# Input projections of a state-space layer as seven-product block multiplications

### What does this kernel compute?

```python
pc = hc @ w_in[layer][:, :OFF_CF]
xb_c = jax.nn.silu(dwconv_centred(pc[..., :XB_CH], conv_w[layer][:, :XB_CH], conv_b[layer][:XB_CH]))
...
p = h @ w_in[layer]
xl = jax.nn.silu(dwconv_centred(p[..., :XB_CH], conv_w[layer][:, :XB_CH], conv_b[layer][:XB_CH]))
cl = jax.nn.silu(dwconv_centred(p[..., OFF_CF:OFF_Z], conv_w[layer][:, XB_CH:], conv_b[layer][XB_CH:]))
...
y_f = ssd_scan(xs, dtl[:, :, 0], a[0], bf, cf, hf_ctx)
y_b = ssd_scan(xs[:, ::-1], dtl[:, ::-1, 1], a[1], bb[:, ::-1], cb[:, ::-1], hb_ctx)[:, ::-1]
y = y_f + y_b + d_skip[layer].astype(jnp.float32)[:, None] * xs.astype(jnp.float32)
...
z = p[..., OFF_Z:OFF_F]
y_ssd = rmsnorm(y * jax.nn.silu(z), ssd_norm_w[layer]) @ w_ssd_out[layer]
```

### What does the change do?

The eight channel tiles of a group are made in four pairs. For a pair, the two tiles, the two halves of the 1024 inputs, and alternate blocks of 128 tokens make a 2 by 2 by 2 block multiplication, done with seven products (p1 to p7) of four products each, on 384 columns (pairs 0 to 2) or 256 columns (pair 3). GpSimd makes four sums of weight quarters per pair (s1 to s4), DVE makes four sums of token quarters once, and the partial results are put together in SBUF tiles `raw`: ACT takes four quarters of each pair out of PSUM, DVE adds three. The centre tap and the other taps then read `raw` in SBUF. A pair's tiles are handled odd one first. The first `z` tile is cut into four pieces, three of them between the products of pair 3. The loops over the groups on ACT, DVE, POOL and the DMA queue are written out. `gate_yT` keeps one group; the first three groups' y goes to DRAM and is read back during the last group, since the token sums lie in its place.

The core of the diff:

```diff
...
+    STATE_AT = FREE + 2 * SLOT_BYTES + (ALLT + TT) * GW * 4
+    area = Area(STATE_AT, STATE_AT + TT * GW * 4)
+    w_sum = [area(f"w_sum{i}", [P, KD // 2, P]) for i in range(4)]
+    area = Area(STATE_AT + TT * GW * 4, STATE_AT + TT * GW * 4 + 4 * HPG * P * 4)
+    raw = [area(f"raw{i}", [P, W1]) for i in range(4)]
+    conv_b = area("conv_b", [P, W1])
...
+    h_sum = [h_sum[0], h_sum[3], h_sum[2], h_sum[1]]
+    y_rows = nc.dram_tensor("y_rows", [GROUPS - 1, P, 4 * SEQ], F32).ap()
+    s_y_out = sem("s_y_out")
+    s_y_back = sem("s_y_back")
...
     STATES_AT = {3: [0, 1], 4: [2, 3, 4]}
+    TILE_ORDER = [1, 0, 3, 2, 5, 4, 7, 6]
+    TOP_BANK, SUM_BANK = [0, 1], [3, 2]
+
+    def window(i):
+        more = i + 1 < 4
+        turned = [f"turned{2 * i - 1}"] if i else [], [f"turned{2 * i - 2}"] if i else []
+        if more:
+            return ([f"p6_{i}", f"p1_{i + 1}", f"p7_{i}"] + turned[0] + [f"p5_{i + 1}", f"p4_{i}", f"p3_{i}"] + turned[1] + [f"p2_{i + 1}"])
+        return [f"p6_{i}", f"p7_{i}", f"p4_{i}", f"p3_{i}"] + turned[0] + turned[1]
+
     ssd_pe = Steps(sem("ssd_pe"),
-                   ["conv0"] + [n for m in range(6) for n in (f"conv{m + 1}", f"turned{m}")] + ["conv7"]
...
+    def pair_weight(g, i, r, c):
+        w = slot[SSD_SLOT[g % 2, "ab"[i // 2]][0]][:].rearrange("p (k m c) -> p k m c", k=KD, m=4)
+        return w[:, c * (KD // 2):(c + 1) * (KD // 2), 2 * (i % 2) + r, :]
+
+    def pair_blocks(i):
+        return ALLT // 2 if i < 3 else TT // 2
+
...
+
+            def load_ssd(what, w, i):
+                sp.dma_start(slot[SSD_SLOT[g % 2, what][0]][:], row(w, i)).then_inc(w_loaded[SSD_SLOT[g % 2, what][0]], 16)
+
+            if g:
+                ssd_pe.after(sp, "p4_3", g - 1)
...
+            if g:
+                ssd_dve.after(sp, "gated3", g - 1)
+                sp.dma_start(y_rows[g - 1], gate_yT[:, 0:4, :].rearrange("p m t -> p (m t)")).then_inc(s_y_out, 16)
+            ssd_pe.after(sp, "p4_1", g)
...
-        ssd_pe.after(sp, "conv7", GROUPS - 1)
+        ssd_pe.after(sp, "p4_3", GROUPS - 1)
+        conv_sums.after(sp, "s4_3", GROUPS - 1)
         load_chunk(0, io["w_f"], 0)
+        sp.wait_ge(s_y_out, 16 * (GROUPS - 1))
+        sp.dma_start(gate_yT[:, 4:2 * KD, :].rearrange("p (g m) t -> p g (m t)", m=4), y_rows.rearrange("g p f -> p g f")).then_inc(s_y_back, 16)
...
+        def quarter_out(g, i, name, step, r, l):
+            ssd_pe.after(act, f"{step}_{i}", g)
+            if name == "first11" and i == 0 and g:
+                ssd_pe.after(act, "diagonal7", g - 1)
+            elif name == "first11" and i >= 2:
+                ssd_dve.after(act, f"tap{2 * i - 4}_4", g)
+            ssd_act.done(act.activation(raw_half(2 * i + r, l), above(i, pair_blocks(i)), ACT.Copy), f"{name}_{i}")
+
+        quarter_out(0, 0, "first11", "p1", 0, 0)
...
+        for g in range(GROUPS):
...
+            def centre(m):
+                n = conv_width(m)
+                q = TILE_ORDER.index(m)
+                if m % 2:
+                    ssd_dve.after(act, f"done22_{m // 2}", g)
+                    ssd_act.after(act, f"done21_{m // 2}", g)
+                else:
+                    ssd_dve.after(act, f"done12_{m // 2}", g)
+                if q >= 2:
+                    ssd_act.after(act, f"silu{TILE_ORDER[q - 2]}", g)
+                ssd_act.done(act.activation(conv_of(m)[:, 0:n], raw_tile(m)[:, 0:n], ACT.Identity,
+                                            scale=g_conv[:, m, 2:3], bias=g_conv[:, m, CONV_K:CONV_K + 1]), f"centre{m}")
+
+            def silu(m):
+                ssd_dve.after(act, f"tap{m}_4", g)
+                if m < 4:
+                    ssd_dve.after_last(act, f"gated{m}", g)
+                q = TILE_ORDER.index(m)
+                if 2 <= m < 4:
+                    ssd_pe.after(act, f"turned{m - 2}", g)
+                for dst, c0, n in silu_parts(m):
+                    last = act.activation(dst, conv_of(m)[:, c0:c0 + n], ACT.Silu)
+                ssd_act.done(last, f"silu{m}")
+
+            def token(u):
+                ssd_pe.after(act, f"turned{u}", g)
+                if u == 1:
+                    ssd_pool.after_last(act, "x_dt1", g)
+                bank = turn_bank(u)
+                for lo, hi in ((0, 4), (4, 6)):
+                    src = ps[:, bank + lo // 4, 0:(hi - lo) * P].rearrange("p (t c) -> p t c", c=P)
+                    dst = x_tok[:, lo:hi, u * P:(u + 1) * P] if u < 4 else b_tok[:, lo:hi, u - 4, :]
+                    last = act.activation(dst, src, ACT.Copy)
+                ssd_act.done(last, f"token{u}")
...
+            if g:
+                quarter_out(g, 0, "first11", "p1", 0, 0)
+            for i in range(3):
+                if i or g:
+                    quarter_out(g, i, "first12", "p6", 0, 1)
+                if i:
+                    silu(2 * i - 1)
+                quarter_out(g, i, "first22", "p7", 1, 1)
+                if i:
+                    silu(2 * i - 2)
+                quarter_out(g, i + 1, "first11", "p1", 0, 0)
+                quarter_out(g, i, "done21", "p4", 1, 0)
+                if i == 0:
+                    ssd_dve.after(act, "g_skip", g)
+                centre(2 * i + 1)
+                if i:
+                    token(2 * i - 1)
+                centre(2 * i)
+                if i:
+                    token(2 * i - 2)
+                if i == 1:
                     ssd_act.after_last(act, "decay7", g)
                     act.wait_ge(s_sum_rows, 16 * 2 * GROUPS)
                     load_sums(0)
                     load_sums(1)
-
-                ssd_pe.after(act, f"conv{m}", g)
-                if m == 0:
-                    ssd_dve.after(act, "g_skip", g)
-                    ssd_act.after_last(act, "z_silu", g)
-                else:
-                    ssd_act.after(act, f"silu{m - 1}", g)
...
-                ssd_dve.after(act, f"tap{m}_4", g)
-                if m < 4:
-                    ssd_dve.after_last(act, f"gated{m}", g)
-                if 2 <= m < 4:
-                    ssd_pe.after(act, f"turned{m - 2}", g)
-                for dst, c0, n in silu_parts(m):
-                    last = act.activation(dst, conv[:, c0:c0 + n], ACT.Silu)
-                ssd_act.done(last, f"silu{m}")
-                if 1 <= m < 7:
-
-                    u = m - 1
-                    ssd_pe.after(act, f"turned{u}", g)
-                    if u == 0:
-                        ssd_pool.after_last(act, "x_dt1", g)
...
+        def pair_product(out, left, right, start):
+            for k in range(KD // 2):
+                last = pe.matmul(out, left[:, k, :], right(k), start=(start and k == 0), stop=(k == KD // 2 - 1), skip_group_check=not start)
             return last
 
-        pe.wait_ge(*ssd_weights(0, 0, "a"))
-        conv_product(0, 0, 0, range(1))
+        def p1(g, i):
+            if i % 2 == 0:
+                pe.wait_ge(*ssd_weights(g // 2, g % 2, "ab"[i // 2]))
+            if i:
+                ssd_dve.after(pe, f"done11_{i - 1}", g)
+            elif g:
+                ssd_dve.after(pe, "state1_4", g - 1)
+            n = pair_blocks(i)
+            ssd_pe.done(pair_product(above(i, n), pair_weight(g, i, 0, 0), lambda k: h_half(k, 0, n), True), f"p1_{i}")
+
+        def p2(g, i):
+            if i:
+                ssd_act.after(pe, f"done21_{i - 1}", g)
+            n = pair_blocks(i)
+            ssd_pe.done(pair_product(above(i + 1, n), pair_weight(g, i, 0, 1), lambda k: h_half(KD // 2 + k, 0, n), True), f"p2_{i}")
+
+        def from_sum(g, q, i):
+            if g == 0 and i == 0:
+                dt_dve.after(pe, f"t{q}")
+            n = pair_blocks(i)
+            return lambda k: in_blocks(h_sum[q - 1][:, k, 0:n * P])
+
+        def p5(g, i):
+            conv_sums.after(pe, f"s1_{i}", g)
+            if i >= 2:
+                ssd_dve.after(pe, f"done12_{i - 2}", g)
+            elif g and i == 0:
+                ssd_act.after(pe, "z3", g - 1)
+            elif g:
+                ssd_dve.after(pe, "cb7", g - 1)
+            ssd_pe.done(pair_product(below(i, pair_blocks(i)), w_sum[0], from_sum(g, 1, i), True), f"p5_{i}")
+
+        def p6(g, i):
+            conv_sums.after(pe, f"s2_{i}", g)
+            ssd_act.after(pe, f"first11_{i}", g)
+            ssd_pe.done(pair_product(above(i, pair_blocks(i)), w_sum[1], from_sum(g, 2, i), False), f"p6_{i}")
+
+        def p7(g, i):
+            conv_sums.after(pe, f"s3_{i}", g)
+            ssd_act.after(pe, f"first12_{i}", g)
+            ssd_pe.done(pair_product(above(i, pair_blocks(i)), w_sum[2], from_sum(g, 3, i), False), f"p7_{i}")
+
+        def p4(g, i):
+            ssd_act.after(pe, f"first22_{i}", g)
+            ssd_pe.done(pair_product(above(i, pair_blocks(i)), pair_weight(g, i, 1, 1), from_sum(g, 4, i), False), f"p4_{i}")
+
+        def p3(g, i):
+            conv_sums.after(pe, f"s4_{i}", g)
+            ssd_dve.after(pe, f"done22_{i}", g)
+            n = pair_blocks(i)
```

(203 more changed lines are left out.)

126 lines of the change are left out of this document (70 added, 56 removed).

### Where does the old version spend its time?

One profiled execution on the slowest core, in us unless ns is written; L12 is line 12 of the kernel. 1 busy time (PEld: TensorE's weight loads), 2 busy tenths in 40 slices (PEclk: granted clock), 3 DMA queues, 4 the chain that ended last, 5 costly groups with the idle time before them and its releaser, 6 DMA issues.

```text
span 3123.6 us, 43848 instructions
## 1 busy us (share of the span) xinstructions
PE 2995.2 (96%) x15990; PEld 1790.3 (57%) x15991; DVE 1324.4 (42%) x2223; ACT 865.6 (28%) x1698; POOL 353.2 (11%) x337
## 2 busy tenths in 40 slices
PE   8999999999999899998999969998999999999999
PEld 4555655655888333332333313333887888888887
DVE  4555464744355222221222212222675677454552
ACT  4445363610212121221222211221434455211100
POOL 0202011521001000000000000001211453000000
PEclk9999999999999899999999989999999999999999
DMA  5414323346124799879999698999220221122121
GB/s 218 154 66 145 128 95 128 146 155 215 54 82 174 307 400 408 325 303 405 395 392 398 233 406 335 395 399 348 90 112 1 80 86 74 59 87 81 54 81 57
DMA packets 137462, 630.21 MB, mean 202 GB/s; under 512 B 14256, under 2 KB 55088, under 8 KB 77200
## 3 DMA queue, kind: packets, MB, share of 16 engines
q1 hardware_dynamic: 106896, 554.16, 45.4%
q0 software_dynamic: 10896, 38.41, 3.8%
q10 hardware_dynamic: 19568, 36.21, 3.3%
HBM read 593.47 MB, written 35.26 MB: 201 GB/s over the span
## 4 chain that ended last, share of the span: by engine, by line
PE 85%; DMA 5%; DVE 4%; ACT 2%; issue 2%; POOL 1%; SPq 1%; ACTq 0%; DVEq 0%; another core or an unknown queue 0%; POOLq 0%
PE ps L330 25%; PE ps L2450 19%; PE ps L2422 10%; PE ps L2091 10%; PE ps L279 6%; DMA slot<-in_w_exp 4%; PE ps L2185 2%; PE ps L2703 2%; PE ps L2194 2%; PE ps L2675 1%; PE ps L2413 1%; PE ps L2408 1%; PE ps L2658 1%; DMA slot<-in_w_mod 1%; PE ps L2632 1%
## 5 line engine op out<-in xcount | busy, mean ns | idle before, releaser
L2450 PE MATMUL ps<-slot,xT_blk 128*32 128x512 f32 (+1 forms) x3840 | 673.6, 611 | 74.6 <-DMA slot<-in_w_exp 72.8
L2450 PEld LDWEIGHTS ps<-slot,xT_blk 128*32 128x32 f32 (+1 forms) x3840 | 184.0, 125 | 471.5 <-issue 364.8
L2422 PE MATMUL ps<-slot,aT 128*32 128x256 f32 (+1 forms) x2912 | 331.1, 455 | 0.0
L2091 PE MATMUL ps<-hT,slot 128*128 128x512 f32 (+1 forms) x896 | 308.1, 501 | 0.0
L3239 DVE TENSOR_TENSOR gate<-ps,b_row 128x256 f32<-128x256 f32 (+1 forms) x60 | 33.5, 558 | 510.7 <-PE ps L2450 510.7
L2422 PEld LDWEIGHTS ps<-slot,aT 128*32 128x32 f32 (+1 forms) x2912 | 128.1, 119 | 212.0 <-issue 175.9
L2091 PEld LDWEIGHTS ps<-hT,slot 128*128 128x128 f32 x896 | 167.9, 190 | 128.5 <-issue 119.7
L2839 DVE SCALAR_TENSOR_TENSOR conv<-ps,g_conv,conv 128x510 f32<-128x510 f32 (+1 forms) x224 | 133.3, 631 | 170.2 <-ACT conv L1561 166.8
L3235 DVE MEMSET b_there<- 128x1 f32 x60 | 3.5, 59 | 359.4 <-DMA b_few<-in_b_gu 344.2
L1755 ACT ACTIVATE y_row<-ps 128x512 f32<-128x512 f32 (+1 forms) x61 | 30.0, 492 | 393.1 <-PE ps L2422 393.1
L330 PE MATMUL ps<-in_t,in_s 128*128 128x264 f32 x528 | 124.7, 386 | 0.5 <-issue 0.5
(11 more groups left out here) (518 smaller groups left out, 4663.3 us busy)
## 6 DMA issues: line engine op xcount, KB each, us to landing
slot<-in_w_exp SPq DMA_DIRECT2D x384, 1024.0 KB, 9.1
in_w<-in_w_ffn SPq DMA_DIRECT2D x22, 1024.0 KB, 4.8
expert_rows<-zero SPq DMA_DIRECT2D x4, 4608.0 KB, 24.8
slot<-in_w_xbc SPq DMA_DIRECT2D x8, 2048.0 KB, 7.7
sum_here<-sum_rows ACTq DMA_DIRECT2D x32, 512.0 KB, 3.6
w_modT<-in_w_modT POOLq DMA_DIRECT2D x32, 512.0 KB, 3.8
rnn_w<-in_w_rnn SPq DMA_DIRECT2D x16, 1024.0 KB, 4.8
out_w<-in_w_ffn_out SPq DMA_DIRECT2D x8, 1408.0 KB, 8.7
```

The costliest lines, as they stand in the source:

```text
L2091: last = pe.matmul(ps[:, 2 * (m % 2) + part, 0:n], w[:, (k * 4 + m % 4) * P:(k * 4 + m % 4 + 1) * P], hT[:, k, c0:c0 + n], start=(k == 0), ...
L2422: last = pe.matmul(ps[j * rows:(j + 1) * rows, Y_BANK_OF[s], 0:width], aT[s][:, 2 * half + c, tile * rows:(tile + 1) * rows], slot[4 + k / ...
L2450: last = pe.matmul(GATE_PS[s][tile * rows:(tile + 1) * rows, half, :], xT_blk[:, k, first:first + rows], slot[i // 4][:, at:at + 512], sta ...
```

### What were the times without the change?

| what | value |
|---|---|
| median of 3 runs | 3127.45 us (3127.22 to 3131.87) |
| profiled execution, its time | 3125.53 us |
| its span in the trace | 3123.6 us |
| busy PE, DVE, ACT, POOL over the span | 96%, 42%, 28%, 11% |
| granted TensorE clock, mean | 0.985 |
| stretch 190 to 310 us (about one group): busy PE, DVE, ACT, POOL | 119.57, 61.97, 52.59, 21.10 us of 120 |
| stretch 57 to 590 us (all four groups and what follows at once): the same | 528.24, 291.28, 252.29, 96.89 us of 533 |

### Did it help?

About level: a run takes 0.33% more time than it did.

The changed kernel takes 3137.95 us (median of 10 runs, 3133.78 to 3142.77), the kernel before 3127.25 us. The ratio is 1.0033, 95% interval 1.0024 to 1.0043: slower by 10.7 us. The profiled execution spans 3136.1 us (before 3123.6).

What follows compares the result with a forecast made beforehand. TensorE was taken to bound the projections, with DVE and ACT following with room to spare. 36 us saved, less 22 of waits and 2 of sums, gave about 12 us less: 3115 us, 8 times in 10 between 3097 and 3135.

Steps and rivals of the forecast that it cites:

- Seven products for eight save 36 us: Group projections on PE: product columns fall from 45056 to 39424; at 1.7 ns, 9 us less a group, 36 us in all.
- The added work fits beside PE, taps at 0.75 us: Projections: four weight sums of about 1.7 us stand against some 18 us of products per pair; taps fill about half.
- the slower side: Taps in SBUF beside busy GpSimd stretch toward 1.09 us; chain waits 10 us a group, product windows too: about 3140 us, 0.17.
- The chain would make PE wait 5 to 6 us a group, 22 us in all: Behind each group's last projection product: chain of about 16 us, with only about 11 us of PE work under it.
- Moving three quarters of a z tile forward takes work from under the chain: End of projections: a whole z tile of 7.0 us followed the last product before; three quarters of it now come earlier.
- The sums at the start cost 2 us: At the start, DVE's sums cost perhaps 2 us.
- the DRAM trip nothing: The DRAM round trip is off the path.

### Why was the prediction wrong?

The prediction was 3115 us, 3097 to 3135, with 0.66 for faster; the measured time is 3137.95 us, slower by 10.7 us and outside the range.

**Main cause.** GpSimd's token products, `x_end` and `x_dt`, which scale the transposed tokens for the scan, now hold up DVE's taps, because the taps read both inputs in SBUF. Two taps, on tokens and context, take about 2.35 us alone and 5.33 to 5.35 us beside `x_end` and `x_dt`; in a group the taps of tiles 5 and 4 lose some 6.7 us (3.10, 5.33 and 5.35 against three times 2.35), and ACT, DVE and PE wait for tile 4 in turn. With only the start of three `x_end` tiles and of `x_dt` moved behind the last tap, the kernel took 3115.04 us: 22.9 us less than the changed kernel, and 12.5 us less than the kernel before. With `x_dt` alone moved there it took 3126.24 us. The Trainium skill states this in "SBUF — State Buffer", section "Who interferes with whom": a VectorE instruction with two SBUF inputs contends with a GpSimd instruction that reads SBUF, because its second input comes through a read interface that they share. The Trainium skill adds on the same page, section "Summary: rules for kernel authors", that of such two the one that issues second is blocked until the first finishes. By that rule a tap that meets `x_dt` waits for all that is left of it; the trace agrees, one tap of 0.75 us took 3.77 us and ended 0.5 us after an `x_dt` of 3.80 us.

**Seven products for eight save 36 us: right.** From starts in the traces, a product tile of 768 columns took 10.33 us and one of 512 took 6.87, so a group took 6 x 10.33 + 2 x 6.87 = 75.7 us; the new products take 2.58 us (384 columns) and 1.72 us (256), 21 x 2.58 + 7 x 1.72 = 66.2 us. That is 9.5 us a group, 38 us in all; the prediction had rounded 9.6 down to 9.

**The added work fits beside PE, taps at 0.75 us: the step that failed.** The price was read from taps with an input in PSUM, which GpSimd did not disturb: all 224 took at most 752 ns, also under `x_dt`. The rows of the kernel before held a warning, which was used only for the slower side: the fade of the chunk state (a DVE product), both inputs in SBUF, took 0.69 us alone and 1.09 us on average. The taps went to means of 843 to 1224 ns on the long columns. In the projections the added work did fit, PE had no wait in those of group 1; behind them it did not.

**The chain would make PE wait 5 to 6 us a group, 22 us in all: right without the taps' loss, half of what it cost with it.** The prediction reckoned about 16 us from a group's last projection product to its last state product, by way of six taps, SiLU, decay and mask, with about 11 us of PE work under it. With the token products out of the way it was 16.5 us, 5.1 us of them waits; 2.0 of these ended on `x_end`, which that edit itself makes late. In the changed kernel it is 22.8 us. PE waits 8.4 us there, and 3.4 us more go into products at the lower clock: 11.8 us against 9.5 us saved, some 47 us in four groups where the sum had 22. Against 38 us saved, and with 1.8 us that the groups start later, that makes some 11 us slower, as measured. From the start of group 1 to that of group 2 it now takes 139.83 us, before 137.47: 2.4 us more a group.

**The lower clock was not in the sum.** The granted clock falls to 0.87 on average over the 26.2 us from the last projection product to the end of the first chunk, in which PE has waits of 2.8, 1.7 and 3.6 us. With the waits filled by products that nobody reads it stayed at 1.00, and the kernel took 3134.47 us, 3.5 us less than the changed kernel: a follow-on of the waits and the smaller part.

**Moving three quarters of a z tile forward takes work from under the chain: not what cost.** With those quarters back behind the last product the time was 3137.63 us, as without. The last product then waits for an addition that stands behind the delayed taps.

**The sums at the start cost 2 us, the DRAM trip nothing: the first not shown, the second right.** The first projection product starts at 42.28 us instead of 40.52, but not for the sums: the products ahead of it took 5.79 us instead of 4.37, at a granted clock of 0.71 instead of 1.00, and began before the sums did. In the kernel with the token products moved, with the same code there, they took 4.37 us, and the first projection product started at 41.06. What the sums cost, no run shows. The y that comes back from DRAM lands by 554.5 us and is first read at 619.2.

**The slower side named the right mechanism.** It said that taps in SBUF beside a busy GpSimd would stretch toward 1.09 us, with 3140 us, and it was given 0.17. It was written as a stretch of each tap; what counts is which tap meets which GpSimd instruction. `x_end` and `x_dt`, 10 us in one block, start when the x tokens are ready, just when the last tiles' taps begin, where nothing covers a delay. It also let PE wait in the projections, and there it did not wait. The weight sums also slow taps (two in 4.2 us for 2.3), but early in a group, where DVE has room.

### What carries over to other kernels?

When an input of a VectorE instruction moves from PSUM to SBUF, price it anew beside whatever GpSimd does at that time, by a row with both inputs in SBUF; its time alone does not tell. Look at the position: a block of GpSimd work that reads SBUF, started by the same event as the tail of VectorE's work, lands on the critical chain even when both engines are less than half busy (VectorE 45% and GpSimd 14% of the span here). Work on a second engine that is needed only later should be ordered behind that tail by an explicit wait.

### What did the runs show of the hardware?

- A VectorE tap with both inputs in SBUF lasted 3.77 us beside a GpSimd product of 3.80 us, 0.75 us alone; with one input in PSUM, 0.75 us either way.
- The block follows the GpSimd work: with both token products moved behind the taps, a VectorE product on 1024 columns (both inputs in SBUF) that met `x_dt` took 4.57 us instead of 1.22. It cost little there: the mask behind it had its ScalarE input at 269.07 us and began at 269.69, 0.6 us later.
- TensorE's granted clock was 0.87 over a stretch of 26.2 us with 8.4 us of waits (2.8, 1.7, 0.25 and 3.6 us), and 1.00 over one of 20.0 us with 5.1 us of waits, the longest 2.0 us. The length of one wait did not tell: with the z quarters put back behind the last product, a wait of 3.57 us was followed by a z half at full clock, 3.70 us, where in the changed kernel one of 3.58 us was followed by the same products in 5.33 us.
